# Hybrid decoder layer on one core: eight of twelve modulation parts moved from the first stage into the attention stage

## The chip, the cores and the metric

One core of one Trainium2 chip runs the whole program. The metric is device time in microseconds (us). Three runs of the kernel before gave 1949.06, 1952.73 and 1953.72 us, median 1952.73.

## The reference

One decoder layer on `x` (512 tokens of 1024 features, f32) with a conditioning vector `c` (1024). Cut to what matters here:

```python
mod = silu(c) @ ada_w + ada_b            # 1024 -> 6*1024
shift1, scale1, gate1, shift2, scale2, gate2 = split(mod, 6)
h = rms_norm(x, norm_mix_w) * (1 + scale1) + shift1
x = x + gate1 * (w_out(sig(G_a h) * MLA(h) + sig(G_b h) * RWKV7(h)))
h2 = rms_norm(x, norm_ffn_w) * (1 + scale2) + shift2
x = x + gate2 * MoE(h2)                  # top 4 of 32 experts, SwiGLU
```

`ada_w` is 1024 x 6144 f32, 25.2 MB. Only `shift1` and `scale1`, the first third, are needed to form `h`. The other four rows of 1024 are needed after the mixer.

## The kernel before

The program is written by hand, engine by engine, in stages; each stage is one block that all engines enter and leave together. In order: `phase_adaln` (modulation and `h`), `phase_project` (projections for RWKV), `phase_rwkv`, `phase_mla` (latent attention), `phase_output` (gates, `w_out`, residual), routing, experts. In a block every engine works through its own list in the order of the code. Waits are on counters (`pe`, `act`, `vec`): an engine waits for a named step of another.

A **chunk** is one piece of weights of up to 2 MB (128 partitions x 8 blocks x 512 columns, f32), loaded by SyncE's queue (SP) into one of three slots of `g.ring`. In `phase_adaln` chunks 0 to 11 are the twelve 512-column parts of `ada_w`, **parts** from here on; parts 0 to 3 make `shift1` and `scale1`.

For each part j, TensorE multiplies the first four 128-row blocks: the stationary operand `g.rep[:, k]` is column k of `silu(c)` copied 128 times, so that the sum comes out on all 128 partitions (L319). VectorE sums the other four blocks by multiply-add (L269, `accumulate`), and a product with all ones adds VectorE's rows up over the partitions (L322). ScalarE copies the bank out (L240). The slot of part j is free for chunk j+3 when both engines are through with it. After part 4, TensorE turns the four rows of parts 0 to 3 into columns (L328), and VectorE copies them out (L277) and forms `gain` (L294). After part 5, TensorE transposes the normalised `x` (L336), and VectorE scales and shifts it into `hT` (L281). At the end SP writes the four remaining rows to `mod_rows` in HBM (L202). `phase_output` reads them back, broadcast over the partitions (L1257).

`phase_project` starts with products of `hT` by the `w_in` chunks (L454).

`phase_mla` has three parts. (1) Normalisation and transposition of the latents (L990). (2) Four **turns** t, one for each 128 tokens. TensorE makes q and kv for the next 128 tokens (`up(t + 1)`, L1002 and L1007) and then waits for VectorE's rotated q and k of this turn (`o2_`, L1192). It transposes them in 16 pieces (L1019) into banks 4 to 7, which ScalarE copies out (L1095). On VectorE a turn begins with a reduction of the squares (L1178). (3) 32 **units** u, one for a head and a block of 128 queries. In unit u TensorE does `scores(u + 2)` (L1027, plus the causal mask, L1028), `turn(u)` (transposes of the probabilities, L1036) and `values(u - 1)` (L1045). VectorE scales an output (L1198), takes the maximum (L1208), negates it (L1210) and inverts a sum (L1202). ScalarE does the exponential (L1132) and copies the transposed probabilities (L1127). The length of a row grows from 128 in units 0 to 7 to 512 in units 24 to 31:

```python
for u in units:
    if u + 2 <= last:
        scores(u + 2)
    turn(u)
    if u:
        values(u - 1)
```

The three slots of the ring are loaded at the start of `phase_mla` with the first three chunks of `phase_output`.

Of the kernel before, what the change touches and what calls it, by code (L numbers as in the profile page):

```python
# [19 lines left out]
F32 = mybir.dt.float32  # L20
# [8 lines left out]
P = 128  # L29
# [76 lines left out]

def ring_chunks(a):
# [5 lines left out]
    chunks = [rows(a["ada_w"], 512 * j, 512 * j + 512) for j in range(12)]  # L113
# [9 lines left out]
ADA0, LO, RKV, MLA, OA, OB, GA, GB, WOUT, N_CHUNKS = 0, 12, 13, 16, 17, 18, 19, 21, 23, 25  # L123
# [17 lines left out]
PE_K = 4  # L141


def phase_adaln(nc, g):

    a = g.a
    with ExitStack() as ctx:  # L147
        (g.stage, g.cond, g.sig, g.rep, g.ada_b_rows, g.ada_sum, g.mod1, g.ffn_w_row, g.xn, g.ss, g.rstd, g.mod1_cols, g.gain) = g.sb(
            ctx, stage=([N_ROWS, P], F32), cond=([P, KD], F32), sig=([P, KD], F32), rep=([P, PE_K, P], F32),
            ada_b_rows=([P, 4, 512], F32), ada_sum=([P, 2, 512], F32), mod1=([P, 4, 512], F32),  # L150
            ffn_w_row=([P, D], F32), xn=([P, NT, D], F32), ss=([P, NT], F32), rstd=([P, NT], F32),
            mod1_cols=([P, 2 * KD], F32), gain=([P, KD], F32))
        rows_in, x_in = (g.sem(ctx, n) for n in ("rows_in", "x_in"))
        row_in = [g.sem(ctx, f"ada_row_in{i}") for i in range(4)]
        pool_s = g.steps(ctx, "a_consts", names("c{}", N_CONSTS))
        accs = range(PE_K, KD)

        def acc_names(j):
            return [f"a{j}_{k}" for k in accs]

        vec_after = {2: ["rstd"], 5: names("mcol{}", 4) + ["gain"], 6: names("h{}", 4), 7: names("h{}", KD)[4:], 10: ["g2"]}
        vec = g.steps(ctx, "a_vec", ["rows", "cols", "cond"] + names("r{}", PE_K) + [x for j in range(12) for x in acc_names(j) + vec_after.get(j, [])])
        act = g.steps(ctx, "a_act", ["sig"] + ["sq0", "sq1", "sq2", "sq3", "std"] + [x for j in range(12) for x in [f"mod{j}"] + (names("xn{}", NT) if j == 1 else [])])
        pe = g.steps(ctx, "a_pe", ["rows"] + [x for j in range(12) for x in [f"k{j}", f"p{j}"] + (names("mcol{}", 4) if j == 4 else []) + (names("h{}", KD) if j == 5 else [])])
        ps = g.ps
        block = ctx.enter_context(nc.Block())


        unused = g.hT[:, 0:2, :].rearrange("p a n -> p (a n)")

        @block.sync
        def _(sp):
# [17 lines left out]
            for i in range(RING, 12 + RING):  # L190
                j = i - RING
                sp.wait_ge(*pe.at(f"k{j}"))
                sp.wait_ge(*vec.at(f"a{j}_{KD - 1}"))
                load_chunk(g, sp, i)
                if j + 4 < 12:

                    load_row(j + 4)


            sp.wait_ge(*vec.at("g2"))  # L200
            sp.wait_ge(*act.at("mod11"))
            sp.dma_start(g.mod_rows, g.mod[0:1, :, :]).then_inc(g.mod_out, 16)  # L202
# [6 lines left out]
        def _(sc):  # L209
            def small(dst, src):  # L210
                sc.dma_start(dst, src).then_inc(g.small_in, 16)
                g.n_small += 16

            g.n_small = 0
            small(g.ffn_w_row[:, :], a["norm_ffn_w"].partition_broadcast(P).rearrange("p a n -> p (a n)"))
# [21 lines left out]
            for j in range(12):  # L237
                sc.wait_ge(*pe.at(f"p{j}"))
                dst = g.mod1[:, j, :] if j < 4 else g.mod[:, (j - 4) // 2, (j % 2) * 512:(j % 2) * 512 + 512]
                sc.copy(dst, ps[1 + j % 3][:, :]).then_inc(*act(f"mod{j}"))  # L240
                if j == 1:
                    sc.wait_ge(*vec.at("rstd"))
                    for t in range(NT):
                        sc.activation(g.xn[:, t, :], g.x[:, t, :], ACT.Copy, scale=g.rstd[:, t:t + 1]).then_inc(*act(f"xn{t}"))
# [1920 lines left out]
```

## Time and profile before

| | |
|---|---|
| median of 3 runs | 1952.73 us (1949.06 to 1953.72) |
| profiled execution, its own time | 1951.76 us |
| its span | 1950.0 us |
| TensorE / VectorE / ScalarE / GpSimd busy | 94% / 73% / 56% / 17% |
| stage `phase_adaln` ends, `phase_project` begins | 89.7 us |
| `phase_mla` | 366 to 490 us; its units from 431.9 us |
| expert weights begin to load | 744 us |

"Busy" is the time in which an engine's instructions run. An fp32 product shows as two records of TensorE; a transpose shows as one. The span starts with the first instruction; all times below count from there. The stages follow each other, so a stage that gets shorter moves all that comes after it by the same amount.

### The profile page before, as it was taken

How to read it: one execution, taken by the hardware profiler on the slowest of the kernel's cores; microseconds unless marked ns; L12 is line 12 of the kernel's file. 1: busy time of each engine (PE TensorE's matmuls, PEld its weight loads, DVE VectorE, ACT ScalarE, POOL GpSimd, SP SyncE). 2: the span in 40 equal slices, each digit the busy share in tenths (PEclk: the TensorE clock that was granted, in tenths of full speed). 3: DMA queues.
4: the chain of work that ended last, by engine and by line, in shares of the span. 5: the costliest groups of instructions: out<-in, count | busy, mean ns of one | idle time of the engine just before them, and what ended most of it. 6: DMA issues, size and time to landing. Idle time of an engine off the chain costs nothing.

```text
span 1950.0 us, 30583 instructions
## 1 busy us (share of the span) xinstructions
PE 1826.4 (94%) x11056; PEld 1413.0 (72%) x11056; DVE 1420.6 (73%) x1609; ACT 1089.9 (56%) x1175; POOL 336.2 (17%) x248
## 2 busy tenths in 40 slices
PE   5999999669999956999999999999999999999998
PEld 2444699248477954888888888888888888888884
DVE  4516733545234446999999999999999999999994
ACT  2013322445312123777777777777777777777771
POOL 4000240120000001122131221221312212212220
PEclk9999999769999956999999999999999999999998
DMA  9920000400131216999999999999999999999996
GB/s 348 347 78 0 2 4 4 157 0 1 43 130 44 87 57 243 382 368 369 366 370 372 365 367 366 371 369 364 370 364 370 369 375 366 369 369 369 369 360 239
DMA packets 247409, 500.39 MB, mean 257 GB/s; under 512 B 14730, under 2 KB 16839, under 8 KB 246131
## 3 DMA queue, kind: packets, MB, share of 16 engines
q1 hardware_dynamic: 235108, 480.87, 67.9%
q0 software_dynamic: 9648, 17.32, 2.4%
q10 hardware_dynamic: 2592, 1.31, 0.2%
q8 instruction: 47, 0.77, 0.2%
q14 instruction: 14, 0.11, 0.0%
HBM read 495.76 MB, written 21.51 MB: 265 GB/s over the span
## 4 chain that ended last, share of the span: by engine, by line
PE 61%; DVE 0%; ACT 0%; ACTq 0%; issue 0%
PE bank L1798 18%; PE bank L1796 18%; PE bank L1797 18%; PE bank L1793 2%; PE bank L1811 1%; PE bank L1783 1%; PE bank L1874 1%; PE bank L1868 1%; DVE sb_e_lo L1994 0%; ACT sb_e_hi L1880 0%; DVE sb_mod L2082 0%; DVE sb_mod L2085 0%; DVE sb_x L2087 0%; ACTq L1729 0%; DVE sb_x_lo L1991 0%; ACT sb_y L1890 0%
## 5 line engine op out<-in xcount | busy, mean ns | idle before, releaser
L1994 DVE TENSOR_TENSOR sb_e_lo<-sb_w_raw,sb_e_hi 128x2048 fp32r<-128x2048 f32 x388 | 875.5, 2284 | 1.8 <-ACT sb_e_hi L1880 1.8
L1880 ACT CAST sb_e_hi<-sb_w_raw 128x2048 fp32r<-128x2048 f32 x389 | 742.7, 1910 | 82.2 <-PE bank L1798 49.0
L1796 PE MATMUL bank<-sb_e_hi,sb_x_hi 128*128 128x512 f32 x1032 | 410.0, 397 | 0.0
L1798 PE MATMUL bank<-sb_e_hi,sb_x_lo 128*128 128x512 f32 x1032 | 404.6, 392 | 0.0
L1797 PE MATMUL bank<-sb_e_lo,sb_x_hi 128*128 128x512 f32 x1032 | 403.7, 391 | 0.0
L1965 POOL TENSOR_TENSOR sb_tick<-sb_ones 128x1 f32<-128x1 f32 x64 | 156.0, 2437 | 874.9 <-DVE sb_row L2063 697.2
L1798 PEld LDWEIGHTS bank<-sb_e_hi,sb_x_lo 128*128 128x128 f32 x1032 | 194.3, 188 | 42.5
L1797 PEld LDWEIGHTS bank<-sb_e_lo,sb_x_hi 128*128 128x128 f32 x1032 | 194.7, 189 | 40.2
L1796 PEld LDWEIGHTS bank<-sb_e_hi,sb_x_hi 128*128 128x128 f32 x1032 | 194.8, 189 | 36.6
L1796 PE MATMUL bank<-sb_e_hi,sb_a_hi 128*128 128x512 f32 x512 | 205.7, 402 | 0.0
L1798 PE MATMUL bank<-sb_e_hi,sb_a_lo 128*128 128x512 f32 x512 | 200.4, 391 | 0.0
L1797 PE MATMUL bank<-sb_e_lo,sb_a_hi 128*128 128x512 f32 x512 | 199.8, 390 | 0.0
L1798 PEld LDWEIGHTS bank<-sb_e_hi,sb_a_lo 128*128 128x128 f32 x512 | 96.1, 188 | 21.0
L1797 PEld LDWEIGHTS bank<-sb_e_lo,sb_a_hi 128*128 128x128 f32 x512 | 96.4, 188 | 18.4
L1796 PEld LDWEIGHTS bank<-sb_e_hi,sb_a_hi 128*128 128x128 f32 x512 | 96.3, 188 | 18.0
L1925 ACT ACTIVATE sb_a_hi<-bank 128x256 fp32r<-128x256 f32 x128 | 49.2, 384 | 94.9 <-PE bank L1811 94.9
L454 PE MATMUL bank<-sb_hT,sb_ring 128*128 128x512 f32 x224 | 96.5, 593 | 1.5 <-PEq L147 1.5
L2036 DVE SCALAR_TENSOR_TENSOR sb_a_lo<-bank,sb_a_hi 128x256 fp32r<-128x256 f32 x128 | 53.9, 421 | 50.3 <-ACT sb_a_hi L1925 50.3
L454 PEld LDWEIGHTS bank<-sb_hT,sb_ring 128*128 128x128 f32 x224 | 42.5, 190 | 55.3 <-issue 55.3
L1887 ACT ACTIVATE sb_mod<-bank 128x256 f32<-128x256 f32 x129 | 49.3, 382 | 49.3 <-PE bank L1798 49.2
L2001 DVE TENSOR_SCALAR sb_mod<-bank 128x256 f32<-128x256 f32 x129 | 54.1, 420 | 30.2 <-ACT sb_mod L1887 30.2
L1883 ACT CAST sb_x_hi<-bank 128x512 fp32r<-128x512 f32 x66 | 38.7, 587 | 55.9 <-PE bank L1783 55.9
(398 smaller groups left out, 2515.8 us busy)
## 6 DMA issues: line engine op xcount, KB each, us to landing
sb_w_raw<-in_w_gate_up_dram SPq DMA_DIRECT2D x262, 1024.0 KB, 6.4
sb_w_raw<-in_w_down_dram SPq DMA_DIRECT2D x128, 1024.0 KB, 7.0
sb_ring<-in_ada_w_dram SPq DMA_DIRECT2D x12, 2048.0 KB, 11.5
sb_ring<-in_w_in_dram SPq DMA_DIRECT2D x7, 2048.0 KB, 10.0
sb_x<-in_x_dram SPq DMA_DIRECT2D x2, 2048.0 KB, 13.1
sb_ring<-in_w_out_dram SPq DMA_DIRECT2D x2, 2048.0 KB, 7.8
sb_e_hi<-y_rows SPq DMA_DIRECT2D x4, 1024.0 KB, 8.3
sb_e_lo<-y_rows SPq DMA_DIRECT2D x4, 1024.0 KB, 15.8
```

Of the source, the lines that this page charges most:

```text
L454: mm = te.matmul(bank[name][:, 0:cols], lhsT, rhs, start=(n == 0), stop=(n == len(pairs) - 1))
L1793: te.matmul(out, g.bias_pick[:, :], g.bias[:, 256 * what:256 * what + 512], start=True, stop=False)
L1796: te.matmul(out, hi[:, k0 + k, :], w_hi, start=(first and k == 0 and what >= 2 * GU), stop=False)
L1797: te.matmul(out, hi[:, k0 + k, :], w_lo, start=False, stop=False)
L1798: mm = te.matmul(out, lo[:, k0 + k, :], w_hi, start=False, stop=(last and k == 3))
L1880: return sc.copy(g.e_hi[:, p % PARTS, :, :], raw(p))
L1887: return sc.activation(gated_c[:, n % 2, :], gate, ACT.Silu, scale=ALPHA)
L1925: sc.activation(g.a_hi[:, 2 * n:2 * n + 2, :], ps[bank][:, 0:2 * P].rearrange("p (k n) -> p k n", k=2), ACT.Copy, scale=1.0 / ALPHA).then_ ...
L1965: po.tensor_tensor(g.tick[:, i:i + 1], g.ones[:, 0:1], g.ones[:, 0:1], ALU.mult).then_inc(ticked, 1)
L1994: return ve.tensor_tensor(g.e_lo[:, p % PARTS, :, :], raw(p), g.e_hi[:, p % PARTS, :, :].bitcast(F32), ALU.subtract).then_inc(split_done[p ...
L2001: return ve.tensor_scalar(up_c[:, n % 2, :], ups(n), LIMIT + 1.0, 1.0 - LIMIT, ALU.min, ALU.max)
L2036: ve.scalar_tensor_tensor(g.a_lo[:, at, :], ps[bank][:, 0:2 * P].rearrange("p (k n) -> p k n", k=2), 1.0 / ALPHA, g.a_hi[:, at, :].bitcast ...
```

## The change

Only parts 0 to 3 stay in `phase_adaln`; part 3 gets a buffer of its own (`g.ada_last`) next to the ring's three slots, so that `w_in` chunks follow directly. Rows become columns by one-column products (K=1), and the features are split between VectorE and ScalarE. Parts 4 to 11 (`LATE = 8`) are loaded in `phase_mla`. TensorE multiplies all eight blocks of a part, with one column of `silu(c)` as stationary operand, so the result is a single row in bank 7. There are 64 such **late products**: 4 in each turn, and 48 in the 32 units, alternately 1 and 2. At the end of each part VectorE adds the bias to the row (and for parts 8 and 9 applies `norm_ffn_w`), and SP writes it to `mod_rows`. Since bank 7 is taken, the transposes of the turns rotate through banks 4 to 6. The chunks of `phase_output` are loaded into a slot when the last part in it is done. The 512 KB broadcast load of `norm_ffn_w` is gone; two rows of 2 KB take its place.

```diff
@@ phase_adaln, TensorE
-            for j in range(12):
+            def modulation(j):
...
+            def columns(j):
+                te.wait_ge(*act.at(f"mod{j}"))
+                for i in range(4 * j, 4 * j + 4):
+                    mm = te.matmul(ps[0][:, i:i + 1], g.mod1[0:1, j, P * (i % 4):P * (i % 4) + P], g.ones[0:1, 0:1], start=True, stop=True)
+                return mm
+
+            for j in js:
+                modulation(j)
+            columns(0)
+            columns(1)
+            te.wait_ge(*act.at(f"xn{NT - 1}"))
+            for k in range(5):
+                features(k)
+            columns(2)
+            features(5)
+            columns(3).then_inc(*pe("mcol"))
+            te.wait_ge(*vec.at("h0"))
+            features(6)
+            te.wait_ge(*act.at("h1"))
+            features(7)
@@ phase_mla
+        def in_turn(t):
+            return late_steps(4 * t, 4 * t + 4)
+        def in_unit(u):
+            return late_steps(16 + 3 * u // 2, 16 + 3 * (u + 1) // 2)
@@ phase_mla, SP
-            for i in range(OA, OA + RING):
-                load_chunk(g, sp, i)
+            for j in range(RING):
+                late_chunk(sp, j)
+            for j in lates:
+                sp.wait_ge(*vec.at(f"md{j}"))
+                sp.dma_start(g.mod_rows[:, j // 2, 512 * (j % 2):512 * (j % 2) + 512], row(j)).then_inc(row_out[j % RING], 16)
...
@@ phase_mla, TensorE
+            def late(j, k):
+                if k == 0:
+                    te.wait_ge(late_in[j % RING], 16 * (j // RING + 1))
+                    if j:
+                        te.wait_ge(*vec.at(f"md{j - 1}"))
+                mm = te.matmul(ps[7][0:1, :], g.cond[:, k:k + 1], staged(j)[:, k, :], start=(k == 0), stop=(k == KD - 1))
+                if k == KD - 1:
+                    mm.then_inc(*pe(f"md{j}"))
...
+                for j, k in in_turn(t):
+                    late(j, k)
                 te.wait_ge(*vec.at(f"o2_{t}"))
                 for j in range(4):
-                    if t:
-                        te.wait_ge(*act.at(f"tq{t - 1}{j}"))
+                    if 4 * t + j >= 3:
+                        te.wait_ge(*act.at(tqs[4 * t + j - 3]))
...
                 if u + 2 <= last:
                     scores(u + 2)
+                for j, k in in_unit(u):
+                    late(j, k)
                 turn(u)
@@ phase_mla, VectorE (after inverse(u - 1) in a unit, after o2_ in a turn)
+            def late(n):
+                j = int(n[2])
+                ve.wait_ge(*pe.at(n))
+                ve.wait_ge(bias_in[j % 2], 16 * (j // 2 + 1))
+                if j >= RING:
+                    ve.wait_ge(row_out[j % RING], 16 * (j // RING))
...
+                ve.tensor_tensor(row(j), ps[7][0:1, :], bias_rows[j % 2], ALU.add).then_inc(*vec(f"scale{j}"))
+                ve.wait_ge(*vec.at(f"scale{j}"))
+                ve.wait_ge(ffn_in, 32)
+                ve.scalar_tensor_tensor(row(j), row(j), 1.0, ffn_half[j - 4], ALU.add, ALU.mult).then_inc(*vec(n))
@@ phase_mla, ScalarE, before oT is overwritten
+                if j < RING:
+                    sc.wait_ge(row_out[j], 16 * len(range(j, LATE, RING)))
```

Where the instructions stand now. TensorE at the end of `phase_adaln`, from the last part there to the first products of `phase_project` (L303 and L306 of the changed kernel are L319 and L322 of before, L316 is `columns`, L310 the transposes of the features, L449 the projection):

```order
L303 MATMUL bank<-sb_ada_last,sb_rep 128x512 x4
L306 MATMUL bank<-sb_ada_sum,sb_ones 128x512
L316 MATMUL bank<-sb_ones,sb_mod 128x1 x8
L310 MATMUL bank<-sb_ident,sb_xn 128x128 x20
L316 MATMUL bank<-sb_ones,sb_mod 128x1 x4
L310 MATMUL bank<-sb_ident,sb_xn 128x128 x4
L316 MATMUL bank<-sb_ones,sb_mod 128x1 x4
L310 MATMUL bank<-sb_ident,sb_xn 128x128 x8
L153 UNCONDITIONAL_BRANCH
L441 UNCONDITIONAL_BRANCH
L449 MATMUL bank<-sb_hT,sb_ring 128x512 x80
```

Eight parts of four L319 and one L322 each are gone from here. What follows part 3 is small: 16 one-column products and 32 transposes.

TensorE in the first units of the attention, before (L1027 scores, L1028 mask, L1036 turn, L1045 values):

```order
L1027 MATMUL bank<-sb_mod,sb_x 128x128
L1028 MATMUL bank<-sb_causal,sb_ident 128x128
L1036 MATMUL bank<-sb_ident,sb_qk 128x128
L1045 MATMUL bank<-sb_v_tok,sb_probT 128x64
L1027 MATMUL bank<-sb_mod,sb_x 128x128
L1028 MATMUL bank<-sb_causal,sb_ident 128x128
L1036 MATMUL bank<-sb_ident,sb_qk 128x128
L1045 MATMUL bank<-sb_v_tok,sb_probT 128x64
```

and in the changed kernel (the same lines are L1077, L1078, L1086 and L1095; L1037 is the late product):

```order
L1077 MATMUL bank<-sb_mod,sb_x 128x128
L1078 MATMUL bank<-sb_causal,sb_ident 128x128
L1037 MATMUL bank<-sb_ring,sb_cond 1x512 x2
L1086 MATMUL bank<-sb_ident,sb_qk 128x128
L1095 MATMUL bank<-sb_v_tok,sb_probT 128x64
L1077 MATMUL bank<-sb_mod,sb_x 128x128
L1078 MATMUL bank<-sb_causal,sb_ident 128x128
L1037 MATMUL bank<-sb_ring,sb_cond 1x512
L1086 MATMUL bank<-sb_ident,sb_qk 128x128
L1095 MATMUL bank<-sb_v_tok,sb_probT 128x64
```

The late products stand between the mask of one unit and the turn of an earlier one, two and one in alternation.

VectorE in unit 15, where part 8 ends (L1279 maximum, L1281 its negation, L1273 inverse, L1269 scaling of an output):

```order
L1279 TENSOR_REDUCE sb_stat<-bank 128x1
L1281 TENSOR_SCALAR sb_stat<-sb_stat 128x1
L1273 RECIPROCAL sb_stat<-sb_stat 128x1
L1207 TENSOR_TENSOR sb_oT<-bank,sb_w_lo 1x512
L1210 SCALAR_TENSOR_TENSOR sb_oT<-sb_oT,sb_ffn_row 1x512
L1269 TENSOR_SCALAR sb_o_tok<-bank,sb_stat 128x64
L1279 TENSOR_REDUCE sb_stat<-bank 128x1
```

Two instructions on one partition now stand ahead of the next unit's maximum, and they wait for TensorE's last product of the part.

## Rows read from the trace of the kernel before

**Rows 1.** The page's first line.
```profile
span 1950.0 us, 30583 instructions
```
**Rows 2.** Timeline of TensorE, first stage: start, duration, line, operands, count, idle time before.
```profile
31.28 6.40 PE L319 MATMUL bank<-sb_ring,sb_rep 128*128 128x512 f32 x8 [5.04 <-DMA sb_ring<-in_ada_w_dram]
...
38.37 3.60 PE L319 MATMUL bank<-sb_ring,sb_rep 128*128 128x512 f32 x8
41.81 1.02 PE L322 MATMUL bank<-sb_ada_sum,sb_ones 128*128 128x512 f32 x2
...
53.00 1.91 PE L336 MATMUL bank<-sb_ident,sb_xn 128*128 128x128 f32 x16
...
87.20 1.02 PE L322 MATMUL bank<-sb_ada_sum,sb_ones 128*128 128x512 f32 x2
89.70 35.86 PE L454 MATMUL bank<-sb_hT,sb_ring 128*128 128x512 f32 x83 [1.48 <-PEq L147]
```
**Rows 3.** Timeline of VectorE, first stage: part 3 arrives; four features.
```profile
36.68 0.75 DVE L269 SCALAR_TENSOR_TENSOR sb_ada_sum<-sb_ring,sb_cond,sb_ada_b_rows 128x512 f32<-128x512 f32 x1 [2.22 <-DMA sb_ring<-in_ada_w_dram]
...
55.97 2.96 DVE L281 TENSOR_SCALAR sb_hT<-bank,sb_gain,sb_mod_cols 128x512 f32<-128x512 f32 x4
```
**Rows 4.** Timeline of ScalarE: rows of part 3 and of part 11.
```profile
42.87 0.58 ACT L240 COPY sb_mod<-bank 128x512 f32<-128x512 f32 x1 [3.64 <-PE bank L322]
...
88.26 0.58 ACT L240 COPY sb_mod<-bank 128x512 f32<-128x512 f32 x1 [4.85 <-PE bank L322]
```
**Rows 5.** Windows: PE, PEld, DVE, ACT, POOL busy, granted clock, DMA share, GB/s.
```profile
38.00:40.00 2.00, 2.00 (x6) 0.90 (x5) 1.72 (x3) 1.23 (x2) 0.00 (x0) 1.00 1.05 387
...
58.00:60.00 2.00, 2.00 (x12) 1.99 (x11) 1.87 (x4) 0.00 (x0) 0.00 (x0) 0.50 1.05 386
```
**Rows 6.** DMA issues of the page: count, KB, us to landing.
```profile
sb_ffn_w_row<-in_norm_ffn_w_dram ACTq DMA_DIRECT2D x1, 512.0 KB, 3.7
```
**Rows 7.** Windows of the attention units, columns as in Rows 5.
```profile
431.90:440.00 8.10, 8.09 (x49) 7.74 (x50) 4.30 (x24) 5.29 (x20) 0.00 (x0) 0.74 0.00 0
...
472.00:480.00 8.00, 8.00 (x55) 6.46 (x54) 3.47 (x13) 4.30 (x11) 0.00 (x0) 1.00 0.00 0
```
**Rows 8.** Timeline of TensorE in the units: an early one, a late one, the end.
```profile
437.23 0.39 PE L1028 MATMUL bank<-sb_causal,sb_ident 128*128 128x128 f32 x2
437.60 0.33 PE L1036 MATMUL bank<-sb_ident,sb_qk 128*128 128x128 f32 x1
...
472.40 1.08 PE L1027 MATMUL bank<-sb_mod,sb_x 96*128 96x512 f32 x2
473.31 0.39 PE L1028 MATMUL bank<-sb_causal,sb_ident 128*128 128x128 f32 x2
473.54 0.60 PE L1036 MATMUL bank<-sb_ident,sb_qk 128*128 128x128 f32 x4
473.97 1.00 PE L1045 MATMUL bank<-sb_v_tok,sb_probT 128*128 128x64 f32 x8
474.81 1.08 PE L1027 MATMUL bank<-sb_mod,sb_x 96*128 96x512 f32 x2
...
484.19 0.66 PE L1036 MATMUL bank<-sb_ident,sb_qk 128*128 128x128 f32 x4 [0.69 <-ACT sb_qk L1132]
```
**Rows 9.** Timeline of TensorE, RWKV stage: products with eight output rows.
```profile
348.50 3.69 PE L809 MATMUL bank<-sb_square,sb_by_head 128*8 128x512 f32 x8
```
**Rows 10.** Timeline of TensorE, turns 0 to 2.
```profile
396.09 3.65 PE L1019 MATMUL bank<-sb_ident,sb_qk 128*96 128x128 f32 x16 [8.22 <-DVE sb_qk L1192]
...
405.94 1.96 PE L1019 MATMUL bank<-sb_ident,sb_qk 128*96 128x128 f32 x16 [0.73 <-DVE sb_qk L1192]
...
410.31 1.88 PE L1007 MATMUL bank<-sb_w_kv,sb_cT 128*128 128x512 f32 x4
417.75 3.65 PE L1019 MATMUL bank<-sb_ident,sb_qk 128*96 128x128 f32 x16 [5.55 <-DVE sb_qk L1192]
```
**Rows 11.** Timeline of VectorE: beginning of turn 2.
```profile
407.75 1.75 DVE L1178 TENSOR_REDUCE sb_ssn<-sb_sqk 128x16 f32<-128x1536 f32 x1 [1.86 <-ACT sb_sqk L1115]
```
**Rows 12.** Timeline of VectorE: an operation on 512 columns of a bank.
```profile
362.86 0.68 DVE L933 TENSOR_TENSOR sb_Bt<-bank,sb_Bt 128x512 f32<-128x512 f32 x1
```

More of the change, by code:

```diff
@@ L112, in ring_chunks @@
     slab = MLA_IN
-    chunks = [rows(a["ada_w"], 512 * j, 512 * j + 512) for j in range(12)]
+    chunks = [ada_chunk(a, j) for j in range(RING)]
     chunks += [rows(a["w_in"], slab + 3 * WIDTH, slab + SLAB)]
@@ L120, in ring_chunks @@
     return chunks
[L123 removed]
+ADA0, LO, RKV, MLA, OA, OB, GA, GB, WOUT, N_CHUNKS = 0, 3, 4, 7, 8, 9, 10, 12, 14, 16
 def slot(g, i):
@@ L141 @@
 PE_K = 4
+LATE = 8
 def phase_adaln(nc, g):
@@ L161, in phase_adaln @@
[L161 to L164, printed above, removed]
+        accs, js, ks = range(PE_K, KD), range(4), range(KD)
@@ L165, in phase_adaln, with weights, loaded @@
         ps = g.ps
         block = ctx.enter_context(nc.Block())
+        bank_of = (4, 5, 6, 7, 2, 3, 4, 5)
         unused = g.hT[:, 0:2, :].rearrange("p a n -> p (a n)")
+        def weights(j):
+            return slot(g, j) if j < RING else g.ada_last[:, :, :]
+        def loaded(j):
+            return chunk_loaded(g, j) if j < RING else (last_in, 16)
         @block.sync
@@ L235, in _ @@
             sc.activation(g.rstd[:, :], g.ss[:, :], ACT.Sqrt, bias=g.eps[:, 0:1], scale=1.0 / D).then_inc(*act("std"))
-            for j in range(12):
+            def modulation(j):
                 sc.wait_ge(*pe.at(f"p{j}"))
[L239 to L244, printed above, removed]
+                sc.copy(g.mod1[:, j, :], ps[1 + j % 3][:, :]).then_inc(*act(f"mod{j}"))
+            modulation(0)
+            modulation(1)
+            sc.wait_ge(*vec.at("rstd"))
+            for t in range(NT):
+                sc.activation(g.xn[:, t, :], g.x[:, t, :], ACT.Copy, scale=g.rstd[:, t:t + 1]).then_inc(*act(f"xn{t}"))
+            modulation(2)
+            modulation(3)
+            sc.wait_ge(*vec.at("gain"))
+            for k in ks[1::2]:
+                sc.wait_ge(*pe.at(f"h{k}"))
+                sc.activation(g.hT[:, k, :], ps[bank_of[k]][:, :], ACT.Identity, bias=g.mod1_cols[:, k:k + 1], scale=g.gain[:, k:k + 1]).then_inc(*act(f"h{k}"))
         @block.vector
@@ L310, in _, with modulation @@
             te.wait_ge(*vec.at(f"r{PE_K - 1}"))
-            for j in range(12):
-                te.wait_ge(*chunk_loaded(g, j))
+            def modulation(j):
+                te.wait_ge(*loaded(j))
                 if j >= 3:
@@ L318, in _ @@
                 for k in range(PE_K):
-                    mm = te.matmul(out, g.rep[:, k, :], slot(g, j)[:, k, :], start=(k == 0), stop=False)
+                    mm = te.matmul(out, g.rep[:, k, :], weights(j)[:, k, :], start=(k == 0), stop=False)
                 mm.then_inc(*pe(f"k{j}"))
@@ L1192, in _ @@
                 ve.tensor_tensor(x2, tmp[2], tmp[3], ALU.add).then_inc(*vec(f"o2_{t}"))
+                for n in ends(in_turn(t)):
+                    late(n)
             def output(u):
@@ L1212, in _ @@
                     inverse(u - 1)
+                for n in ends(in_unit(u)):
+                    late(n)
             inverse(last)
```

163 lines of the change are left out of this document (80 added, 83 removed).

## The prediction

> **What bounds the kernel now.** I read the page first: the span is 1950.0 us [rows 1], and the stages run one after the other. So the change is worth what it takes from the first stage, less what it adds to the attention stage. I then read both stages in the timelines and in windows.
>
> The first stage is bound by the transfer of weights. VectorE waits 2.22 us for part 3 [rows 3], TensorE waits 5.04 us for part 2 [rows 2], and the queues move 387 GB/s with all engines of the DMA busy [rows 5]. One part is 2.097 MB, so 5.42 us; eight of them are 43.3 us.
>
> The attention units are bound by TensorE. The reader should look at a late unit [rows 8]: the scores start at 472.40, the mask at 473.31, the turn at 473.54, the values at 473.97, the next scores at 474.81. Each duration less the distance to the next start is 0.16 to 0.17 us every time (1.08 - 0.91, 0.39 - 0.23, 0.60 - 0.43, 1.00 - 0.84). A constant like that is the drain of a pipeline; a wait would make the distance longer. The unit takes 2.41 us, and TensorE starts the next instruction whenever it can. The window from 472 to 480 shows TensorE busy for 8.00 of 8.00 us, VectorE at 3.47, ScalarE at 4.30 [rows 7]. In an early unit there is a small wait: the mask starts at 437.23 and the turn at 437.60, 0.37 where 0.23 would do [rows 8].
>
> **First stage: what goes.** In the kernel before part 3 is in the slot at 36.68 [rows 3], its last product starts at 41.81 [rows 2], and its row is copied out from 42.87 to 43.45 [rows 4]. This chain stays as it is, since part 3 follows part 2 in the queue as before. But the 512 KB broadcast ahead of it is gone [rows 6]: 0.524 MB at 387 GB/s are 1.35 us, and everything that waits for the weights moves up by that. TensorE is then free at 41.81 + 0.86 - 1.35 = 41.3 (0.86 is 3.44 us, the distance from 38.37 to 41.81, over four products).
>
> Then come 16 one-column products and 24 transposes before the columns are complete. A one-column product is two records that each load 128 columns of weights. The nearest row is the values: eight records in 0.84 us [rows 8], 0.21 us for a product, 3.4 us for 16. I bound this by 1 us in all (the columns cost nothing) and 5 us. A transpose is (1.91 - 0.17) / 16 = 0.11 us [rows 2], 24 are 2.6 us. So the columns are there at 47.3. VectorE copies them and forms the gain, some 0.6 us with both handovers, and does four features at 0.74 us [rows 3] to 50.9; ScalarE does the other four beside it. The last two groups of transposes are hidden under these features. From the end of a stage to the first product of the next the trace has 89.70 - 88.84 = 0.86 us [rows 2, 4]. The projection begins at 51.7 instead of 89.7: **-38.0 us**. Its first chunks are there: `w_in` follows part 3 with 1 MB and 2 MB, until about 43.5, and a third by 49.
>
> **The clock.** After 41.3 TensorE has only short work. In the kernel before transposes alone, with a gap of 2 us, end with the granted clock at 0.50 from 58 to 60 [rows 5], which is 1.2 GHz. So the projection starts at the lower level. What that costs is in two rows: four products took 6.40 us at the lower level and 3.60 at 2.4 GHz, 2.8 us more [rows 2]. I take **+2.3**, between 0 (the clock stays up) and 3. The page "TensorE: Matmul & The Clock Gate" of the Trainium skill (Part 4) says that transposes do not count as activity for the clock; by that rule the cost here is certain, and the small gain that I take below for the start of the units would be 0, which makes the sum 1.0 us higher.
>
> **Units: what comes.** 48 late products of 512 columns. The nearest row for one output row is a product with eight output rows, four in 3.69 - 0.17 = 3.52 us, 0.88 each [rows 9]; with 128 output rows it is 0.86 [rows 2]. The number of output rows makes no difference, so I take 0.86: 48 x 0.86 = **+41.3**, bounds 40.9 and 42.2.
>
> They don't stand beside anything, but they fill the few waits there are: 0.14 us in each of eight early units, and 0.69 us ahead of the last turn [rows 8], together **-1.8**. A long product also lets the next load of weights run under it; one record of the values is 0.105 us, so at most 32 x 0.105 = 3.4 us, at least nothing. I take **-1.0**.
>
> The first product of a part waits until VectorE has taken the row of the part before out of bank 7. In units 5 and 21 the end of a part and the start of the next stand side by side. VectorE's addition is 0.68 us on 512 columns of a bank [rows 12] and some 0.4 for both handovers: 1.1 in unit 5; in unit 21 a second operation makes it 1.8. In unit 15 the two operations delay the next maximum, and with it the exponential for which the turn of unit 16 waits; with one late product ahead of that turn, about 0.9 is left over. Together **+3.8**, between 1.3 (an operation on one partition is short) and 5. Queued behind VectorE's wait are an output, a maximum and its negation; at the other ends of parts TensorE has over 2.5 us of work meanwhile, which hides them. SP waits for these rows too; the chunks behind it are due 20 us later or more.
>
> **Turns.** Of 16 late products the four in turn 0 lie in a gap of 8.22 us, and those of turns 2 and 3 in gaps of 5.55 us and more [rows 10]. In turn 1 the gap is 0.73 us [rows 10]. The four products take 3.44 us from 405.2, so part 4 ends at 408.6; VectorE's addition waits for it and ends at 409.5; its reduction of turn 2, in the kernel before at 407.75 after 1.86 us of idle time [rows 11], starts 1.8 us late. The chain from there is VectorE's and GpSimd's and has no slack. The fourth group of transposes now waits for ScalarE's copy of the first, so `up(3)` starts later too, about 0.5 us beyond that. **+2.3**, bounds 0 and 4. On the other hand turn 3 has products close to the units. The units begin in a window at clock 0.74 [rows 7], some 4 us at the lower level, worth 2 us, and the last transposes run at it too. I take **-1.0**, bounds 0 and -3.5.
>
> The end of the stage: part 11 is done in unit 31. After it TensorE still has a turn (0.43 us) and two sets of values (0.84 us each) [rows 8], over 2.1 us with the handovers between them, and meanwhile its row is written to HBM. ScalarE waits for that write before it uses the buffer: 0, at most 1.
>
> **Sum.** -38.0 + 2.3 = -35.7; 41.3 - 1.8 - 1.0 + 3.8 = +42.3; turns +1.3. Together +7.9 us. The profiled execution took 1951.76 us, 1.0 under the median, so 1959.7 against it and 1960.6 against the median: I say **1960**. All bounds at one end give -7 and +17.
>
> Why it doesn't pay: before, TensorE multiplied only four blocks of a part, beside transfers that set the pace anyway; now it multiplies all eight, and three quarters of them stand in a stage where it is the bound.
>
> **Rivals.**
> (a) The units are not bound by TensorE, and most late products vanish in waits that the records hide. The ends of its records are modelled, which speaks for it; the constant 0.17 us and the unit's regular 2.41 us speak against. It decides if a unit has more than 0.5 us of real slack; at 1 us and more for 1.3 us of late work the units grow by some 8 us: -35.7 + 8 + 1.3, about 1926, a clear gain. The Trainium skill's first page, "Trainium Kernel Development and Optimization" (Performance Expectations, on reading a trace), warns that busy time of products says little about how near TensorE is to its limit. Chance 0.12.
> (b) The same mechanism as forecast, but the loads of weights hide under the late products (-3.4), the row operations are short (+1.3), and the clock is up when the units start (-3.5): +0 to +1, 1949 to 1956, no change that can be told. Chance 0.23.
> (c) Waits pile up. VectorE's late row makes each end of a part a stall of 2 us (7 or 8 of them in place of 3), the turns lose 4 us: about +15, 1966 to 1972. Chance 0.13.
> (d) My forecast, 1955 to 1966. Chance 0.52.
>
> **Numbers.** A difference of 0.3%, 5.9 us, is about what a measurement of this kernel can tell from no change; slower means over 1958.6, faster under 1946.9. Slower: (c) and about four fifths of (d), 0.57. Faster: (a), 0.12. No difference: the rest, 0.31. The range from 1948 to 1968 leaves out (a) and half of (c), 0.18.
>
> **What would show it.** The projection's first product at 51 to 53 us, with the clock at 0.50 for its first 3 us or so. In the units each late product 0.86 us after the one before. A late unit that was 2.41 us at 3.3 or 4.1. The units together up by some 42 us. VectorE's first reduction of turn 2 about 1.8 us later against the stage's start. All from the RWKV stage to the latents unchanged. I am wrong if late units stay under 3 us, if a late product takes much less than 0.86 us, or if the projection starts after 55.

## The result, and the profile after it

The changed kernel takes 1969.34 us (median of 8 runs, 1965.65 to 1971.51) where the kernel before takes 1951.45 (8 runs beside them): ratio 1.0089, 95% interval 1.0078 to 1.0100. It is slower, and by more than the range allowed. Its profiled execution took 1968.91 us with a span of 1967.1, so 17.15 us more than the 1951.76 of before; the sum had +7.9.

Where did the 9.25 us between them come from? I cut both traces at the same four places: the first load of the attention stage (SyncE's load of `w_q`), TensorE's first transposes of the latents, its first scores, and its first product of the output stage.

| stretch | before | after | change | predicted |
|---|---|---|---|---|
| start of the program to the load of `w_q` | 366.47 | 333.32 | -33.15 | -35.7 |
| to the latents' transposes | 6.47 | 6.47 | 0 | 0 |
| turns, to the first scores | 58.97 | 60.17 | +1.20 | +1.3 |
| units, to the output stage | 58.19 | 106.85 | +48.66 | +42.3 |
| the rest, to the end of the execution | 1461.66 | 1462.10 | +0.44 | 0 |

The -1.0 that the prediction took for the clock at the start of the units stands in its row of the turns (2.3 - 1.0), though it works in the units.

**First stage.** The timelines of after, TensorE, then VectorE and ScalarE: start, duration, engine, line, operands, count of records, idle time before with what ended it. Line 316 is the one-column products, 310 the transposes, 449 the projection.

```profile
41.90 1.02 PE L306 MATMUL bank<-sb_ada_sum,sb_ones 128*128 128x512 f32 x2
42.85 1.94 PE L316 MATMUL bank<-sb_ones,sb_mod 1*128 1x1 f32 x16
44.72 2.41 PE L310 MATMUL bank<-sb_ident,sb_xn 128*128 128x128 f32 x20
47.06 1.05 PE L316 MATMUL bank<-sb_ones,sb_mod 1*128 1x1 f32 x8
...
48.63 1.05 PE L316 MATMUL bank<-sb_ones,sb_mod 1*128 1x1 f32 x8
51.06 1.97 PE L310 MATMUL bank<-sb_ident,sb_xn 128*128 128x128 f32 x8 [1.38 <-DVE sb_hT L287]
54.15 2.90 PE L449 MATMUL bank<-sb_hT,sb_ring 128*128 128x512 f32 x3 [1.12 <-PEq L153]
```
```profile
36.49 0.75 DVE L270 SCALAR_TENSOR_TENSOR sb_ada_sum<-sb_ada_last,sb_cond,sb_ada_b_rows 128x512 f32<-128x512 f32 x1 [2.23 <-DMA sb_ada_last<-in_ada_w_dram]
```
```profile
53.07 0.78 ACT L246 ACTIVATE sb_hT<-bank,sb_mod_cols,sb_gain 128x512 f32<-128x512 f32 x1 [0.76 <-PE bank L310]
63.01 0.59 ACT L489 COPY sb_raw<-bank 128x512 f32<-128x512 f32 x1 [9.17 <-PE bank L449]
```

The reader should see three things. Part 3 is in its slot at 36.49, against 36.68 before [rows 3]: the loads did not move up. Eight one-column products take 44.72 - 42.85 = 1.87 us, 0.23 each, and all of the columns' work lasts from 42.85 to about 49.6. And the last transposes wait for VectorE's features, and ScalarE's last feature waits for them: these transposes are not hidden.

Windows of after: busy time and instructions of PE, PEld, DVE, ACT, POOL, granted clock, DMA share, GB/s.

```profile
2.00:4.00 2.00, 0.00 (x0) 0.00 (x0) 1.12 (x1) 0.00 (x0) 1.43 (x6) 1.00 0.26 56
...
54.00:56.00 2.00, 1.85 (x3) 0.85 (x4) 0.18 (x2) 0.00 (x0) 0.00 (x0) 0.50 0.00 0
56.00:58.00 2.00, 2.00 (x4) 0.85 (x3) 0.00 (x0) 0.00 (x0) 0.00 (x0) 0.60 0.00 0
...
396.00:398.00 2.00, 2.00 (x10) 1.88 (x11) 0.38 (x1) 0.76 (x2) 0.00 (x0) 0.50 0.01 2
398.00:400.00 2.00, 1.33 (x9) 1.00 (x6) 0.00 (x0) 1.64 (x4) 0.00 (x0) 0.76 0.83 223
400.00:402.00 2.00, 2.00 (x14) 1.46 (x14) 1.14 (x6) 1.98 (x5) 0.00 (x0) 1.00 1.05 410
```
The same window at the start, of the kernel before:
```profile
2.00:4.00 2.00, 0.00 (x0) 0.00 (x0) 1.12 (x1) 0.00 (x0) 1.43 (x6) 1.00 0.77 259
```

The broadcast lay mostly at 2 to 4 us, when the queues move 259 GB/s before and 56 after: in a lull, far from the 387 GB/s of [rows 5]. Nothing behind it was held up. The projection starts with the clock at 0.50, as predicted; the clock rises between 56 and 58. The units (first scores at 399.96) start with the clock at 1.00, better than predicted.

**Units.** TensorE's timeline of after in the late units. Line 1037 is the late product, two records each; 1077 the scores, 1078 the mask, 1086 the turn, 1095 the values.

```profile
480.84 1.08 PE L1077 MATMUL bank<-sb_mod,sb_x 96*128 96x512 f32 x2
481.75 0.39 PE L1078 MATMUL bank<-sb_causal,sb_ident 128*128 128x128 f32 x2
482.07 1.02 PE L1037 MATMUL bank<-sb_ring,sb_cond 128*1 128x512 f32 x2
483.02 0.66 PE L1086 MATMUL bank<-sb_ident,sb_qk 128*128 128x128 f32 x4
483.51 1.00 PE L1095 MATMUL bank<-sb_v_tok,sb_probT 128*128 128x64 f32 x8
484.35 1.08 PE L1077 MATMUL bank<-sb_mod,sb_x 96*128 96x512 f32 x2
...
485.58 1.88 PE L1037 MATMUL bank<-sb_ring,sb_cond 128*1 128x512 f32 x4
487.39 0.66 PE L1086 MATMUL bank<-sb_ident,sb_qk 128*128 128x128 f32 x4
...
488.72 1.08 PE L1077 MATMUL bank<-sb_mod,sb_x 96*128 96x512 f32 x2
```

From scores to scores a unit takes 484.35 - 480.84 = 3.51 us with one late product and 488.72 - 484.35 = 4.37 with two; it was 2.41 without [rows 8]. So the second product costs 0.86 and the first 1.10. The extra 0.24 lies at the borders of the group, and the starts show where. Mask to what follows it: 0.32 (482.07 - 481.75), before 0.23. Last product to turn: 0.95 (483.02 - 482.07), not 0.86. Turn to values: 0.49, before 0.43. There are 32 such groups of late products, one in each unit: 32 x 0.24 = 7.7 us. The sum had no such term; it had even subtracted 1.0 there.

The waits at ends of parts, in TensorE's timeline of after, units 5, 16 and 21 (the last bracket is the idle time before the row and what ended it):

```profile
414.27 1.02 PE L1037 MATMUL bank<-sb_ring,sb_cond 128*1 128x512 f32 x2 [0.86 <-DVE sb_oT L1205]
...
446.03 0.55 PE L1086 MATMUL bank<-sb_ident,sb_qk 128*128 128x128 f32 x3 [0.40 <-DVE sb_stat L1279]
...
464.01 1.02 PE L1037 MATMUL bank<-sb_ring,sb_cond 128*1 128x512 f32 x2 [1.58 <-DVE sb_oT L1210]
```

Lines 1205 and 1210 are VectorE's operations on the row of the part before, and line 1279 is the maximum that they delay. Together the waits are 2.84 us.

### The profile page after: what moved, and what is told of

It is laid out like the page before. It is cut to its first block, busy times and chain, and to the rows that moved or that the text cites. A ratio compares the mean times of both kernels' runs of the same rounds, so it can differ in the third digit from the quotient of the medians.

```text
span 1967.1 us, 30678 instructions
## 1 busy us (share of the span) xinstructions
PE 1854.7 (94%) x11120; PEld 1405.6 (71%) x11120; DVE 1398.2 (71%) x1579; ACT 1091.0 (55%) x1171; POOL 337.4 (17%) x248
## 4 chain that ended last, share of the span: by engine, by line
PE 60%; DVE 0%; ACT 0%; ACTq 0%; issue 0%
PE bank L1870 18%; PE bank L1868 18%; PE bank L1869 18%; PE bank L1865 2%; PE bank L1883 1%; PE bank L1855 1%; PE bank L1946 1%; PE bank L1940 0%; DVE sb_e_lo L2066 0%; ACT sb_e_hi L1952 0%; DVE sb_mod L2154 0%; DVE sb_mod L2157 0%; DVE sb_x L2159 0%; ACTq L1801 0%; DVE sb_x_lo L2063 0%; ACT sb_y L1962 0%
## 5 line engine op out<-in xcount | busy, mean ns | idle before, releaser
L2037 POOL TENSOR_TENSOR sb_tick<-sb_ones 128x1 f32<-128x1 f32 x64 | 164.8, 2575 | 874.2 <-DVE sb_row L2135 697.2
L449 PE MATMUL bank<-sb_hT,sb_ring 128*128 128x512 f32 x224 | 98.3, 601 | 1.1 <-PEq L153 1.1
L449 PEld LDWEIGHTS bank<-sb_hT,sb_ring 128*128 128x128 f32 x224 | 43.2, 193 | 55.6 <-issue 55.6
## 6 DMA issues: line engine op xcount, KB each, us to landing
sb_e_lo<-y_rows SPq DMA_DIRECT2D x4, 1024.0 KB, 16.6
```

The source lines that it names most:

```text
L449: mm = te.matmul(bank[name][:, 0:cols], lhsT, rhs, start=(n == 0), stop=(n == len(pairs) - 1))
L2037: po.tensor_tensor(g.tick[:, i:i + 1], g.ones[:, 0:1], g.ones[:, 0:1], ALU.mult).then_inc(ticked, 1)
```

## The experiments

Seven kernels ran. Each ratio is to the kernel before, whose median on the same chip was 1950.88 us for experiments 1, 2, 3 and 5 and 1951.63 for 4, 6 and 7. The stretches named below are those of the table, from one profile of each kernel.

**1. One product in place of eight.** Is TensorE's time in the units the cost, or the waits and transfers around it? The kernel leaves out seven of the eight blocks of each late part, so its result is another; only its time is of use.

```diff
-                if k == 0:
-                    te.wait_ge(late_in[j % RING], 16 * (j // RING + 1))
-                    if j:
-                        te.wait_ge(*vec.at(f"md{j - 1}"))
-                mm = te.matmul(ps[7][0:1, :], g.cond[:, k:k + 1], staged(j)[:, k, :], start=(k == 0), stop=(k == KD - 1))
+                if k < KD - 1:
+                    return
+                te.wait_ge(late_in[j % RING], 16 * (j // RING + 1))
+                if j:
+                    te.wait_ge(*vec.at(f"md{j - 1}"))
+                te.matmul(ps[7][0:1, :], g.cond[:, k:k + 1], staged(j)[:, k, :], start=True, stop=True).then_inc(*pe(f"md{j}"))
```

> Each late part is multiplied with its last block only, so 8 late products stand where 64 did (the other seven blocks of each part are left out of the sum). Theory A (each late product costs 0.86 us of TensorE's time in the units, and each change between a stationary operand of one column and one of 128 costs 0.09 us more, some 0.24 us for each group of late products): 42 products fewer in the units are -36.1 us, 26 groups fewer are -6.2 us, the turns give back 1 us, and the waits that the late products had filled come back, +3: about 1929 us against 1969.3 of the changed kernel. Theory B (the loss lies outside the units, in the first stage or behind the attention): well above 1935, because only the 36 us of bare products go. Either way this bounds what the first stage alone is worth: 1951.5 less this time.

Measured: 1928.86 us, ratio 0.9888 (0.9873 to 0.9903). Everything else of the change is still there (loads, rows, waits), and 40 us are gone. The units alone are 39.9 us shorter (66.96 us against 106.85), more than the 36.1 that 42 bare products of 0.86 would give. Side by side in this kernel's own timeline of TensorE, a unit without and a unit with a late product (line 1038):

```profile
443.41 0.39 PE L1077 MATMUL bank<-sb_causal,sb_ident 128*128 128x128 f32 x2
...
444.07 1.00 PE L1094 MATMUL bank<-sb_v_tok,sb_probT 128*128 128x64 f32 x8
444.91 1.08 PE L1076 MATMUL bank<-sb_mod,sb_x 96*128 96x512 f32 x2
445.83 0.39 PE L1077 MATMUL bank<-sb_causal,sb_ident 128*128 128x128 f32 x2
446.14 1.02 PE L1038 MATMUL bank<-sb_ring,sb_cond 128*1 128x512 f32 x2
...
447.59 1.00 PE L1094 MATMUL bank<-sb_v_tok,sb_probT 128*128 128x64 f32 x8
```

Mask to values takes 0.66 us in the first and 1.76 in the second: 1.10 for one product, as in the changed kernel. The cost is TensorE's, and a lone product carries the 0.24.

**2. A stationary operand of 128 columns.** Why 0.24? The product holds one column of the condition vector; its neighbours hold 128 columns. GpSimd spreads each column to 128 here, and the bias rows move to other buffers.

```diff
+            for k in range(KD):
+                po.tensor_scalar(rep8(k), g.ones[:, :], g.cond[:, k:k + 1], None, ALU.mult).then_inc(rep_made, 1)
...
-                mm = te.matmul(ps[7][0:1, :], g.cond[:, k:k + 1], staged(j)[:, k, :], start=(k == 0), stop=(k == KD - 1))
+                mm = te.matmul(ps[7][:, :], rep8(k), staged(j)[:, k, :], start=(k == 0), stop=(k == KD - 1))
```

> The late products with a stationary operand of 128 columns (each column of silu(c) copied 128 times by GpSimd at the start of the stage), all else as in the changed kernel. Theory A (the change between one column and 128 columns costs time): a late unit with one late product goes from 3.51 us to 3.27, one with two from 4.38 to 4.13; 32 groups give -7.7 us, about 1961.6. Theory B (any product put between mask and turn loses that much, because the load of the weights behind it can't be hidden): units stay at 3.51 and 4.38, 1969 us.

Measured: 1963.84 us, ratio 1.0062 (1.0048 to 1.0076). Its timeline of TensorE, an early unit (line 1043 is the late product):

```profile
403.39 0.39 PE L1084 MATMUL bank<-sb_causal,sb_ident 128*128 128x128 f32 x2
403.61 1.02 PE L1043 MATMUL bank<-sb_ring,sb_w_lo 128*128 128x512 f32 x2
404.47 0.27 PE L1092 MATMUL bank<-sb_ident,sb_qk 128*128 128x128 f32 x1
404.58 0.39 PE L1083 MATMUL bank<-sb_mod,sb_x 96*128 96x128 f32 x2
```
The same place in the changed kernel:
```profile
401.18 0.39 PE L1078 MATMUL bank<-sb_causal,sb_ident 128*128 128x128 f32 x2
401.50 1.02 PE L1037 MATMUL bank<-sb_ring,sb_cond 128*1 128x512 f32 x2
402.45 0.33 PE L1086 MATMUL bank<-sb_ident,sb_qk 128*128 128x128 f32 x1
402.61 0.39 PE L1077 MATMUL bank<-sb_mod,sb_x 96*128 96x128 f32 x2
```

Mask to product: 0.22 against 0.32. Product to turn: 0.86 against 0.95. Turn to the next scores: 0.11 against 0.16. All three borders fall back to the spacing of ordinary work; one product has the same 1.02 us in both. The three sum to 0.24. So the surcharge is the change between a stationary operand of one column and one of 128, in both directions, with nothing of it inside the product. From the load of `w_q` to the output stage's first load of `x` this kernel takes 318.84 us against 325.31: 6.5 us less, where 32 groups would give 7.7. In the late units the whole 0.24 is gone (3.27 and 4.13 us, as expected). Of the 1.2 us that are missing, 0.5 are in the turns (60.67 us against 60.17), and 0.7 in the units (99.86 against 106.85), where the units with a wait at the end of a part and the very first gain less. What lengthens the turns was not tried.

**3. Whole parts at once.** If the group costs, fewer groups should pay: all eight products of a part in one unit.

```diff
-            return late_steps(16 + 3 * u // 2, 16 + 3 * (u + 1) // 2)
+            return late_steps(16 + 8 * (6 * u // 32), 16 + 8 * (6 * (u + 1) // 32))
```

> The same 48 late products in the units, but eight at a time, a whole part in one unit, in six units instead of all 32. Theory A (0.24 us for each group): 26 groups fewer are -6.2 us, and the two stalls at the ends of parts that stood inside a group (0.86 and 1.58 us) go, -2.4; against it the waits of the early units are no longer filled, +1, and VectorE, which waits for the row at the end of a part, starts the next maximum late, up to 1.5 us in each of six units, +3 to +6. About 1961 to 1967. Theory B (the loss is a cost of each product, about 1.0 instead of 0.86 us): no less than 1969 us, and eight products in a row take 8.0 us, not 6.9.

Measured: 1966.58 us, ratio 1.0084 (1.0070 to 1.0098). The timeline of TensorE around one group:

```profile
419.85 7.03 PE L1037 MATMUL bank<-sb_ring,sb_cond 128*1 128x512 f32 x16
426.80 0.44 PE L1086 MATMUL bank<-sb_ident,sb_qk 128*128 128x128 f32 x2
...
428.95 0.44 PE L1086 MATMUL bank<-sb_ident,sb_qk 128*128 128x128 f32 x2 [0.61 <-ACT sb_qk L1184]
```

Eight products take 426.80 - 419.85 = 6.95 us, so 0.87 each with the borders counted: the surcharge is per group. But the others run dry meanwhile, and TensorE then waits for ScalarE and VectorE again (0.61 us here; 0.70, 1.35 and 0.81 in other units). The 26 groups fewer and the three waits of 2.84 us that are gone would save 9.1 us. The units are only 3.8 shorter (103.02 us against 106.85): 3.5 us are these new waits, the remaining 1.8 are not traced one by one. In the time 2.8 us are left (1969.34 to 1966.58). Spreading the products had its use.

**4. The broadcast back in.** Does the load that the change removes cost anything?

```diff
+            small(g.ffn_w_row[:, :], a["norm_ffn_w"].partition_broadcast(P).rearrange("p a n -> p (a n)"))
...
-            ve.wait_ge(g.small_in, 16 * 9)
+            ve.wait_ge(g.small_in, 16 * 10)
```

> The 512 KB broadcast load of norm_ffn_w is put back at the head of ScalarE's queue; nothing else differs from the changed kernel. The prediction's step (it delays every chunk of weights by 1.35 us): part 3 reaches VectorE at 37.8 us instead of 36.49, and the projection starts 1.35 us later. Theory A (it moves in the first 4 us, while nothing else is under way, and costs nothing): part 3 at 36.4 to 36.8 us, and the time stays at 1969 us.

Measured: 1968.55 us, ratio 1.0087 (1.0073 to 1.0102), the same as the changed kernel, though a time alone could hardly tell 1.35 us. Part 3 arrives at 36.92, where 37.8 was expected if the broadcast held it up; before, with the broadcast, it came at 36.68. In six of the seven kernels without the broadcast it comes at 36.49 to 36.90, and in one at 38.08. The projection starts at 54.26, against 54.15. The 512 KB cost nothing that can be told.

**5. Other turns.** Eight late products in turn 0, none in turn 1, four in each of turns 2 and 3, and VectorE takes a row while it waits for GpSimd.

```diff
-            return late_steps(4 * t, 4 * t + 4)
+            return late_steps((0, 8, 8, 12)[t], (8, 8, 12, 16)[t])
...
+                for n in rows_in_turn(t):
+                    late(n)
                 ve.wait_ge(*pool.at(f"nw{t}"))
```

> Turns only: eight late products in turn 0 and none in turn 1 (then 4 and 4 as before), and VectorE takes the row of part 4 in turn 1 while it waits for GpSimd. Theory A (turn 1 is where the late products and the row delay VectorE's chain by 1.2 us): that much less between the stage's start and the first scores, 66.6 us to 65.4, about 1968. Theory B (the three banks in rotation cost it): no change, 66.6 us.

Measured: 1965.37 us, ratio 1.0076 (1.0063 to 1.0090). Latents to first scores takes 56.84 us against 60.17 in the changed kernel and 58.97 before. TensorE's timeline in the changed kernel:

```profile
362.66 3.65 PE L1069 MATMUL bank<-sb_ident,sb_qk 128*96 128x128 f32 x16 [4.71 <-DVE sb_qk L1261]
366.10 3.80 PE L1050 MATMUL bank<-sb_w_q,sb_cT 128*128 128x384 f32 x8
```
and here, after eight products in a row:
```profile
351.99 7.03 PE L1040 MATMUL bank<-sb_ring,sb_cond 128*1 128x512 f32 x16
360.31 1.52 PE L1072 MATMUL bank<-sb_ident,sb_qk 128*96 128x128 f32 x12 [1.28 <-DVE sb_qk L1266]
...
363.26 2.75 PE L1053 MATMUL bank<-sb_w_q,sb_cT 128*128 128x384 f32 x8
```

The gain is 3.3 us where 1.2 were expected. The rows show what came on top: the same transposes and products run at full clock. In the window from 360 to 370 the granted clock is 0.66 in the changed kernel and 1.00 here. The long run of late products fills the gap before the transposes up to the last 1.28 us, and the level is still up behind it; after waits of 8.22 us [rows 10] and 4.71 us it was not. VectorE's chain tells the two gains apart: from its reduction of turn 1 to that of turn 2 it takes 11.79 us before, 13.27 in the changed kernel (the late products of turn 1) and 10.09 here, less than before.

The stretch of the turns moves by itself too. Three profiles of the changed kernel's turns have 60.17, 60.21 and 58.33 us (here, experiments 3 and 4), and three of the new turns 56.84, 56.74 and 58.44 (experiments 5, 6 and 7). What holds in all six is the middle: from the transposes of turn 0 to those of turn 2 it is 24.1 to 24.3 us with the old turns and 20.96 with the new, 3.2 us less.

**6. VectorE takes half of each part.** TensorE is the bound and VectorE is not: it is busy 2.21 of 8 us in the window from 472 of the changed kernel. So VectorE sums four blocks of each of the six parts in the units, TensorE multiplies the other four and adds VectorE's sum with one product of ones. The turns are those of experiment 5.

```diff
+        PEK, NPOOL, NDVE, ENDS = 4, 0, 4, (7, 12, 17, 21, 25, 29)
...
+                if j >= 2 and k == KD - 1:
+                    te.wait_ge(*vec.at(f"dv{j}_{NDVE - 1}"))
+                    te.matmul(ps[7][0:1, :], g.ones[:, 0:1], part_sum(j), start=False, stop=True).then_inc(*pe(f"md{j}"))
+                    return
...
+                ve.scalar_tensor_tensor(part_sum(j), staged(j)[:, k, :], g.cond[:, k:k + 1], before, ALU.mult, ALU.add).then_inc(*vec(f"dv{j}_{i}"))
```

> With the turns of the run e5: of each part in the units VectorE sums four blocks (its multiply-adds spread over several units, on two buffers), and TensorE multiplies the other four and adds VectorE's sum with one more product, all five in one unit; VectorE takes the row one unit later. Theory A (TensorE is the bound of the units, VectorE is idle half of the time): 30 products instead of 48 are -15.5 us, 6 groups instead of 32 are -6.2, the stalls at the ends of parts -2.8, the turns -3.3; the waits no longer filled and VectorE's load in the short units give back 5: about 1946.5 us, under the kernel before. Theory B (VectorE's own chain of maximum, negation and output is so close behind TensorE that its 24 multiply-adds lengthen the units by their own 18 us): about 1960 us.

Measured: 1946.25 us (12 runs), ratio 0.9973 (0.9965 to 0.9982). The units have 30 products in 6 groups in place of 48 in 32. Priced as above that is 18 x 0.86 + 26 x 0.24 = 21.7 us; the waits at ends of parts, 2.8, and 3.3 from the turns make 27.8. Measured are 23.1: the units alone are 21.8 us shorter (85.06 against 106.85), so the other engines take back 2.7 of 24.5 there. The kernel is now ahead of the one before. VectorE's operations on the way (groups by line: busy time, mean ns of one, idle time before):

```profile
L1312 DVE SCALAR_TENSOR_TENSOR sb_cn<-sb_ring,sb_cond,sb_cn 128x512 f32<-128x512 f32 x18 | 13.2, 732 | 0.0
```

**7. GpSimd too.** Two blocks on TensorE, three on VectorE, three on GpSimd, which has nothing to do in the units. The edit is against experiment 6.

```diff
-        PEK, NPOOL, NDVE, ENDS = 4, 0, 4, (7, 12, 17, 21, 25, 29)
+        PEK, NPOOL, NDVE, ENDS = 2, 3, 3, (7, 12, 17, 21, 25, 29)
...
+                for i in range(NPOOL):
+                    k = PEK + i
+                    if i == 0:
+                        po.tensor_scalar(pool_sum(j), staged(j)[:, k, :], g.cond[:, k:k + 1], None, ALU.mult).then_inc(*pool(f"pl{j}_{i}"))
...
```

> As e6, but of each part in the units TensorE multiplies two blocks, GpSimd sums three (a multiplication and an addition each, ahead of the others), VectorE three on top of GpSimd's sum, and TensorE adds that with a third product: 18 products instead of 48. Theory A: -25.8 us for the products, -6.2 for the groups, -2.8 for the stalls, -3.3 for the turns, 4 given back: about 1935 us. Theory B (GpSimd and VectorE get in each other's way, or GpSimd, with five operations for a part, is later than the part is due): VectorE's operations get longer beside GpSimd's, the units wait for the row sums, and the time stays over e6.

Measured: 1936.40 us (6 runs), ratio 0.9928 (0.9916 to 0.9940): 15 us less than the kernel before, 33 less than the changed one. TensorE's timeline: one group of three products (lines 1062 and 1060).

```profile
450.31 0.39 PE L1103 MATMUL bank<-sb_causal,sb_ident 128*128 128x128 f32 x2
450.62 1.88 PE L1062 MATMUL bank<-sb_ring,sb_cond 128*1 128x512 f32 x4
452.34 1.02 PE L1060 MATMUL bank<-sb_cn,sb_ones 128*1 128x512 f32 x2
453.29 0.66 PE L1111 MATMUL bank<-sb_ident,sb_qk 128*128 128x128 f32 x4
```
GpSimd's timeline, the start of a part:
```profile
442.08 1.56 POOL L1158 TENSOR_SCALAR sb_w_q<-sb_ring,sb_cond 128x512 f32<-128x512 f32 x1 [2.71 <-DMA sb_ring<-in_ada_w_dram]
```

From its first product to the turn the group takes 453.29 - 450.62 = 2.67 us, one border of 0.09 in it, once in four or five units. GpSimd needs some 8 us for three blocks of a part and then waits for the next chunk of the ring, here 2.71 us: it isn't the bound either.

## Why the prediction was wrong

The sign was right, and so was the reason given for it: the units are bound by TensorE, and three quarters of the late work stands in them. The size was too small by 9.25 us of the profiled execution. Its chance for "slower" has a slip: 0.13 and four fifths of 0.52 are 0.55, not 0.57, so "no difference" would be 0.33. By the prediction's own steps:

- **The failed step** is "A long product also lets the next load of weights run under it ... I take -1.0" in the part on the units. In its place each group of late products costs 0.24 us at its borders, +7.7 in all; the error of this step is 8.7 us. Experiments 1 and 2 show the size and the cause, experiment 3 that it is per group. The bounds of this term, 0 and -3.4, left out the sign that came. The prediction had looked for a cost of narrow operands and thought that it had excluded one: [rows 9], four products with eight output rows in 3.52 us, "0.88 each". It looked inside the group, and the cost stands at its border. The same timeline of the kernel before has it one row earlier:

```profile
344.86 3.70 PE L805 MATMUL bank<-sb_v,sb_head_ones 128*128 128x512 f32 x8 [0.78 <-DVE sb_v L924]
348.50 3.69 PE L809 MATMUL bank<-sb_square,sb_by_head 128*8 128x512 f32 x8
```

  By the prediction's own reading [rows 8], a duration exceeds the distance to the next start by a constant 0.16 to 0.17 us. From the last product with 128 output rows to the first with eight it is 3.70 - (348.50 - 344.86) = 0.06, as it is 1.02 - 0.95 = 0.07 from a late product to the turn. The start comes 0.1 us late: that is the border, and it stood in the trace before the prediction. What the 0.08 inside the group is (3.52 less four times 0.86) was not tried.
- **48 x 0.86**: right, 0.86 for each further product. So was the choice that the number of output rows makes no difference within it.
- **Ends of parts, +3.8**: 2.84 measured, in units 5, 15/16 and 21 as named: 0.86 and 0.40 and 1.58, for 1.1, 0.9 and 1.8. VectorE's operation on one partition takes 0.68 us like one on 128, as taken.
- **Filled waits, -1.8, and the clock**: the wait of 0.69 us before the last turn is gone, and two early units, 1.84 us before, take 4.62 with three late products: less 3 x 0.86 and 2 x 0.24 that is 1.56, so 0.14 a unit was filled as forecast. TensorE starts the units at full clock, where before it had 0.74 in the mean over 8.1 us [rows 7]. Experiment 3 starts them at full clock too and has no late product in the first ones: its first scores and its fifth are 2.73 us apart, against 4.27 before. That is 1.5 us, and 1.0 was taken. The terms of the units then are 41.3 + 7.7 + 2.8 - 1.8 - 1.5 = 48.5, of 48.66 measured.
- **Turns**: the agreement of +1.2 with +1.3 is luck. The 1.0 in it works in the units, so +2.3 was forecast for the turns themselves. The wait was there in kind: VectorE's reduction of turn 2 starts 1.2 us later against the stage's start than before (42.47 us after the load of `w_q` against 41.28), for 1.8. And the same turns took 58.33 us in experiment 4, less than before: the whole stretch moves by more than this term.
- **First stage, -38.0**: -35.55 to the projection's first product. 1.16 of the difference is the broadcast, for which 1.35 had been subtracted at the queues' full rate although it ran in their lull at the start; 0.28 is TensorE's distance from the arrival of part 3 to the product with ones (L306, before L322); 0.75 is the columns, 6.75 us for 6.0, since with its borders a one-column product takes 0.23 and a transpose about 0.12. The features' transposes that "are hidden" were not, but that chain as a whole took 4.55 us for the 4.4 of the sum. This part of the profile moves: in the eight kernels with this stage the projection starts between 52.4 and 55.2, in the mean at 53.4, 1.7 late.
- **Clock at the projection, +2.3**: 0.50 until about 57.6. ScalarE's first copy of its result comes 33.84 us earlier than before (96.85), 1.7 us less than the first product: that is the cost, within bounds. To the load of `w_q` another 0.7 us are lost, which the spread of this start over the kernels (331.0 to 335.0) covers.

With the 0.24 known, the sum would have been 7.9 + 8.7 = +16.6 us, 1968.4 against the profiled execution of 1968.91. That it comes so close is partly luck: the first stage's 2.55 us and the 0.4 of the rest are made up for by the ends of parts (-1.0), the turns (-1.1) and the clock (-0.5). Rival (a) is out: a late unit shows no slack. Rival (b) is out: no load is hidden, the row operations take 0.68 us, and the clock gives 1.5. Rival (c) gives about the right time for a wrong reason: its waits at ends of parts are 2.8 us, and less than forecast.

At the projection the clock is at 0.50, after transposes and one-column products. It was at 1.00 all through them, from 42 to 50, with TensorE busy for 7.67 of 8 us; it falls in the window from 50 to 52 (0.70 in the mean), in which TensorE is busy for only 0.94 us. The Trainium skill's page "TensorE: Matmul & The Clock Gate" (Part 4) has transposes not count for the clock; here the trace agrees in what came of it, but does not tell the transposes from the waits behind them. At the start of the units, where that rule would have given no gain, the clock rises from 0.50 (396 to 398) to 0.76 while the last transposes end, about 1 us ahead of the first scores at 399.96, and is at 1.00 from 400. So the scores did not let it rise. Experiment 1 has the same rise with hardly a late product near: its TensorE runs nothing between 387.4 and the clock's rise but the last turn's transposes:

```profile
393.07 3.51 PE L1068 MATMUL bank<-sb_ident,sb_qk 128*96 128x128 f32 x16 [5.62 <-DVE sb_qk L1260]
```

The clock there is at 0.50 from 390 to 396, at 0.85 in the mean from 396 to 397, and at 1.00 at the first scores (397.25). So transposes alone can end with the clock up, which that rule would not have; the measurement decides. They do not always: in experiment 7 the same transposes start at 394.65, and the clock stays at 0.50 until 5 us into the units. What tells the two apart stays open, and the 1.5 us that the clock gave here are partly luck.

## What to carry to other kernels

Work that is moved under another stage is only free if the stage's bound is another engine; read that stage first, then choose the engine that takes the work. Here the sums cost 49 us in the units on TensorE, against 33 us saved ahead of them; with half of each part on VectorE, and the turns reordered, the change went from 0.9% slower to 0.3% faster, and with all three engines to 0.7% faster. And when small products are put one by one between others, price them at both borders of a group, not by the mean of a long run: a row of n products hides a border cost in the n-th part.

## What the runs showed of the hardware

- A change of the stationary operand between one column and 128 costs about 0.09 us in each direction, and about 0.05 more at the next step; products with the same moving operand are otherwise equally long (1.02 us for two records of 512 columns in both). The same 0.09 stands ahead of products with a stationary operand of eight columns (kernel before, 348.50: 0.1 us late) and ahead of those with one of a single row (0.95 for 0.86, from 41.90 to 42.85 in the changed kernel).
- A product of one moving column is not free: 0.23 us each, as much as one of the values (0.21), which moves 64 columns.
- A late block costs VectorE 0.73 us as a multiply-add of 512 columns, in one case 1.16 beside GpSimd's work; GpSimd needs 1.56 us for a multiplication, at times 2.08, and 1.26 for an addition.
- Where seven microseconds of products fill the gap before them, transposes find the clock still at 1.00: twelve took 1.52 us (experiments 5, 6 and 7), where sixteen took 3.65 at 0.50 behind a wait of 4.71 us.
